# Splitting the key/value projection of an encoder block: a narrower front pass, and projection jobs inside the first attention half

## The chip, the cores and the metric

The kernel runs on all 8 cores of one Trainium2 chip. Each core takes a quarter of one of two sequences as its own 2048 tokens, computes keys and values of all 8192 tokens of that sequence itself, and exchanges nothing with the others. The metric is the device time of the slowest core in microseconds.

## The reference

One encoder block: a combined projection, two attentions in parallel, a gated mixer and a SwiGLU network.

```python
h   = RMSNorm(x)
z   = h @ w_in                 # aq ak av | bq bk bv | ga gb
o_a = GQA(qk-RMSNorm, 2-D axial rotary)(z_a)      # 8 query heads, 2 key/value heads of 64
o_b = DiffAttn(1-D rotary, learned lambda, subln)(z_b)   # 4 heads, two score maps each, values of 128
y   = sig(ga) * (o_a @ w_proj_a) + sig(gb) * (o_b @ w_proj_b)
x   = x + y @ w_out
x   = x + SwiGLU(RMSNorm(x))
out = RMSNorm_final(x)
```

x is 2 x 8192 x 1024, D_FF is 2816. Of the columns of w_in, 256 are the grouped-query keys and values ("A"), 1024 the differential keys and values ("B"), 1024 the queries of both, and 2048 the gates.

## The kernel before

The order on each engine is written out by hand, with semaphores between the engines. Tokens go in 64 tiles of 128 (NT), four tiles making a group (NG = 16 groups); NQ = 16 tiles are the core's own. The stages follow each other on each engine.

**Key/value pass** (kv_sp, kv_pool, kv_pe, kv_act, kv_dve; one iteration a tile). SyncE loads a tile xt of x; GpSimd multiplies it by the norm's gain (xg, L259); ScalarE squares it for the norm (L391); TensorE transposes it into PSUM (kv_pe_T, L327), ScalarE copies it out as xT (L384). TensorE multiplies it by Wkv, 8 chunks of 128 rows, each with 512 columns of B values (L365), 512 of B keys (L366) and 256 of A keys and values (L367). VectorE scales A (L477, L478) and turns the B keys by their rotary table (L486 to L493); ScalarE scales the B values (L445). For each group VectorE norms and turns the A keys (L500 to L521). Finished keys are transposed back on TensorE (L342, L345), copied by ScalarE (L410, L412) and stored to HBM by SyncE: kT_scr, vA_scr and vB_scr. A store waits in SyncE's queue for its data (L287), with the next loads of x behind it. The own tiles come first, and their xT stay on chip.

**Query/gate pass** (qg_*; one iteration an own tile): 16 matmuls of 512 columns for the queries (L622, L623) and 32 for the gates (L590), evicted by ScalarE through a Sigmoid (L645).

**Attention** (at_*; NSTEP = 2048 steps). A step is 128 keys against 512 queries for two score maps. TensorE makes scores two steps ahead into one of two PSUM buffers (L882 in the first half, the A heads; L886 and L887 in the second, the B heads), ScalarE takes exp of 128x1024 values into p_sb (L970), TensorE multiplies by the values (L927; L932, L933) and, every fourth step, sums p_sb over keys (L939; L944). 64 steps are a chunk; at its end VectorE copies the outputs out of PSUM (L1053, L1055), and TensorE's next value matmul waits for that. In the second half VectorE also adds up p_sb (L1068).

The order on TensorE within a step, from at_pe:

```python
while nxt < min(g + (4 if t == 0 else 3), NSTEP):
    at_pe_scores(pe, nxt)
    nxt += 1
...
pe.wait_ge(a.p, g + 1)
if st and ch >= 1:
    pe.wait_ge(a.oev, ch)
```

Mixer and feed-forward network (mix_*, ff_*) follow.

Of the kernel before, what the change touches and what calls it, by code (L numbers as in the profile page):

```python
# [9 lines left out]
F32 = mybir.dt.float32  # L10
# [5 lines left out]
S = 8192  # L16
# [66 lines left out]
def build_program():  # L83
# [7 lines left out]
    w_kv = din("w_kv", [D, 1280])  # L91
# [14 lines left out]
    vB_scr = nc.dram_tensor("vB_scr", [128, 64 * 512], BF16, kind="Internal")  # L106
    g_scr = nc.dram_tensor("g_scr", [NOWN, 2048], BF16, kind="Internal")
# [13 lines left out]
    with ExitStack() as es:  # L121
# [11 lines left out]
        lam_w = m.put("lam_w", [128, 128], F32)  # L133
        U1 = m.put("U1", [128, 8, NOWN], BF16)
# [16 lines left out]
        pT_ap = PS[1][:, 512:1024].bitcast(BF16)  # L151
        pKT_ap = PS[3][:, 512:1024].bitcast(BF16)
# [66 lines left out]
        xT_own = U2[:, 0:16384].rearrange("p (t c n) -> p t c n", t=16, c=8)
        Wq = U2[:, 16384:24576].rearrange("p (c n) -> p c n", c=8)  # L220
        U1f = U1[:].rearrange("p c n -> p (c n)")
        Wkv = U1f[:, 0:10240].rearrange("p (c n) -> p c n", c=8)
        kst = [U1f[:, 10240:12800].rearrange("p (b n) -> p b n", b=5), U1f[:, 12800:15360].rearrange("p (b n) -> p b n", b=5)]
        vstB = m.many(2, "vstB", [128, 4, 512], BF16)
        kv_end = m.off
        kx = [es.enter_context(nc.semaphore(f"k_xin{i}")) for i in range(5)]
        kt = [es.enter_context(nc.semaphore(f"k_tab{i}")) for i in range(3)]
        kko = [es.enter_context(nc.semaphore(f"k_kout{i}")) for i in range(2)]
        kvo = [es.enter_context(nc.semaphore(f"k_vout{i}")) for i in range(2)]
        k = Sems(nc, es, "k_", "w wq wg ones ssq lnx rsx xg xT xTe z vB zA vA kg sqA hsum hln hrs t2 postB u2 usum postA kT kTe gx")  # L230

        KT_SEQ = []
        for it in range(NT + 8):
            if it % 2 == 1 and 0 <= (it - 3) // 2 < NT // 2 and it >= 3:
                KT_SEQ.append((it, "B", (it - 3) // 2))
            if it % 4 == 0 and it >= 8 and (it - 8) // 4 < NG - 1:
                KT_SEQ.append((it, "A", (it - 8) // 4))
            if it == NT + 2:  # L240
                KT_SEQ.append((it, "A", NG - 1))

        def kt_place(kind, n):
            return [x[1:] for x in KT_SEQ].index((kind, n))

        def kv_xT(t):
            return xT_own[:, t] if t < NQ else k_xT[t % 3]

        def kv_pool(pool):
            for c0, c1 in ((0, 512), (512, 1024), (1024, 1280)):  # L250
                pool.dma_start(out=Wkv[:, :, c0:c1], in_=wview(w_kv)[:, :, c0:c1]).then_inc(k.w, 16)
            pool.wait_ge(c.gmix, 16)
            for it in range(NT + 5):
                t = it
                if t < NT:
                    pool.wait_ge(kx[t % 5], 16 * (t // 5 + 1))
                    if t >= 3:
                        pool.wait_ge(k.xT, t - 2)
                    pool.tensor_tensor(out=k_xg[t % 3][:], in0=k_xt[t % 5][:], in1=gmix_b, op=ALU.mult).then_inc(k.xg, 1)  # L259
                if 10 <= it < 18:  # L260
                    pool.dma_start(out=Wq[:, it - 10, :], in_=wview(w_q)[:, it - 10, :]).then_inc(k.wq, 16)
                if 20 <= it < 60 and it % 5 == 0:
                    pool.dma_start(out=Wg[:, it // 5 - 4, :], in_=wview(w_g)[:, it // 5 - 4, :]).then_inc(k.wg, 16)
                if it >= 8 and it % 4 == 0:
                    g = it // 4 - 2
# [1322 lines left out]
```

## Time and profile before

| | us |
|---|---|
| median of 3 runs | 3260.34 |
| lowest, highest of the runs | 3258.26, 3572.16 |
| the profiled execution | 3253.68 |
| its span, slowest core | 3252.6 |
| spans of the 8 cores | 3233.8 to 3252.6 |

The span runs from the first to the last instruction of the slowest core; all rows below are of that core, with times from the start of its span. In the busy time of TensorE (PE) matmuls overlap, and their ends are modelled.

### The profile page before, as it was taken

To read this page: it belongs to the slowest core of one execution; us is meant where nothing else is said; L and a number is where in the kernel's file an instruction comes from. 1 tells how busy PE (TensorE), PEld (TensorE's weight loads), DVE (VectorE), ACT (ScalarE), POOL (GpSimd) and SP (SyncE) were. 2 spreads that over 40 slices of the span, in tenths; PEclk is the share of its full clock that TensorE was granted. 3 is DMA by queue.
4 is the path that set the end of the run, shared out by engine and by line. 5 is a ranking of instruction groups with operands and counts; after the bars stand their busy time and mean duration, and the time that the engine had idled before them with its cause. 6 is when DMAs were issued, how large, how long until landed. Compare 5 with 4: busy or idle time off the path is not lost.

```text
span 3252.6 us, 66298 instructions; the slowest of 8 cores (3233.8 to 3252.6 us)
## 1 busy us (share of the span) xinstructions
PE 2878.2 (88%) x21351; PEld 1103.1 (34%) x21568; DVE 1422.4 (44%) x2235; ACT 2394.6 (74%) x2832; POOL 228.4 (7%) x154
## 2 busy tenths in 40 slices
PE   6888999777777777777899999999999999999999
PEld 3455544322222222222222222222222234444444
DVE  3666666000000001000377777777777777312212
ACT  4556645799999999999999999999999953311111
POOL 4445400000000000000000000000000000000000
PEclk9999999999999999999999999999999999999999
DMA  7666422312211111111311200020020037413212
GB/s 173 172 185 194 156 84 105 91 22 41 44 25 34 35 21 23 27 33 22 79 28 21 63 18 11 15 63 18 11 66 12 18 115 236 147 58 127 78 39 91
DMA packets 149707, 227.73 MB, mean 70 GB/s; under 512 B 71008, under 2 KB 109024, under 8 KB 145408
## 3 DMA queue, kind: packets, MB, share of 16 engines
q1 hardware_dynamic: 122464, 160.03, 15.8%
q0 software_dynamic: 26912, 63.44, 8.8%
q8 instruction: 188, 3.08, 0.4%
q14 instruction: 143, 1.17, 0.1%
HBM read 207.19 MB, written 68.16 MB: 85 GB/s over the span
## 4 chain that ended last, share of the span: by engine, by line
PE 51%; ACT 30%; issue 10%; DMA 5%; DVE 3%; ACTq 1%; SPq 0%; DVEq 0%; POOL 0%; POOLq 0%
ACT p_sb L970 28%; PE ps L886 6%; PE ps L932 5%; PE ps L1429 5%; PE ps L1412 5%; PE ps L1414 5%; PE ps L933 4%; PE ps L590 3%; PE ps L882 3%; DMA xt<-x_all 3%; PE ps L927 2%; PE ps L366 2%; PE ps L365 2%; PE ps L944 1%; PE ps L1210 1%
## 5 line engine op out<-in xcount | busy, mean ns | idle before, releaser
L970 ACT ACTIVATE p_sb<-ps 128x1024 bf16<-128x1024 f32 x2048 | 1934.2, 1027 | 101.3 <-PE ps L887 29.3
L1068 DVE TENSOR_TENSOR accL<-accL,p_sb 128x512 f32<-128x512 f32 x1008 | 696.7, 691 | 239.2 <-ACT p_sb L970 213.9
L882 PE MATMUL ps<-U,kTs 64*64 64x512 bf16 x4096 | 422.5, 397 | 214.0 <-ACT p_sb L970 186.7
L927 PE MATMUL ps<-p_sb,Vs 64*64 64x512 bf16 x4096 | 415.7, 379 | 18.9 <-DVE o_f L1055 18.9
L886 PE MATMUL ps<-U,kTs 64*128 64x512 bf16 x1024 | 388.0, 379 | 21.4 <-ACT p_sb L970 14.0
L933 PE MATMUL ps<-p_sb,Vs 128*128 128x512 bf16 x1024 | 388.1, 379 | 16.8 <-issue 11.6
L887 PE MATMUL ps<-U,kTs 64*128 64x512 bf16 x1024 | 395.5, 386 | 0.0
L932 PE MATMUL ps<-p_sb,Vs 128*128 128x512 bf16 x925 | 360.3, 389 | 0.4 <-ACT p_sb L970 0.3
L882 PEld LDWEIGHTS ps<-U,kTs 64*64 64x64 bf16 x4096 | 138.8, 103 | 607.4 <-issue 606.2
L1053 DVE COPY o_f<-ps 64x1024 f32<-64x1024 f32 x16 | 19.6, 1226 | 559.3 <-PE ps L927 559.3
L886 PEld LDWEIGHTS ps<-U,kTs 64*128 64x128 bf16 x1024 | 94.6, 92 | 427.7 <-issue 427.7
L1450 ACT ACTIVATE p4e<-ps 128x512 f32<-128x512 f32 x88 | 52.5, 597 | 241.5 <-PE ps L1414 241.5
L932 PEld LDWEIGHTS ps<-p_sb,Vs 128*128 128x128 bf16 x1024 | 98.2, 96 | 232.6 <-issue 230.7
L259 POOL TENSOR_TENSOR xg<-xt,vec_b 128x1024 bf16<-128x1024 f32 x64 | 154.0, 2421 | 203.7 <-DMA xt<-x_all 163.1
L1412 PE MATMUL ps<-U,Wgs 128*128 128x512 bf16 x690 | 164.9, 379 | 1.3 <-DVE U L1480 0.5
L1414 PE MATMUL ps<-U,Wus 128*128 128x512 bf16 x690 | 165.1, 379 | 0.7
L1480 DVE TENSOR_TENSOR U<-p4e,ps 128x512 bf16<-128x512 f32 x88 | 60.4, 688 | 235.9 <-ACT p4e L1450 235.9
L939 PE MATMUL ps<-p_sb,ones_b 128*32 128x512 bf16 x2048 | 159.0, 388 | 0.0
L1429 PE MATMUL ps<-Wd,U 128*128 128x512 bf16 x690 | 151.5, 379 | 4.4 <-DVE U L1480 3.7
L366 PE MATMUL ps<-U,xT 128*128 128x512 bf16 x376 | 147.8, 393 | 4.9 <-DVE t L488 2.2
L927 PEld LDWEIGHTS ps<-p_sb,Vs 64*64 64x64 bf16 x4096 | 140.4, 105 | 30.2 <-issue 24.9
L391 ACT ACTIVATE xjunk<-xt 128x1024 bf16<-128x1024 f32 x64 | 67.7, 1058 | 109.4 <-DMA xt<-x_all 109.4
(168 smaller groups left out, 2940.0 us busy)
## 6 DMA issues: line engine op xcount, KB each, us to landing
xt<-x_all SPq DMA_DIRECT2D x64, 512.0 KB, 6.9
r_f<-r_scr SPq DMA_DIRECT2D x32, 512.0 KB, 3.6
tab<-tab_all SPq DMA_DIRECT2D x20, 512.0 KB, 8.6
kT_scr<-U SPq DMA_DIRECT2D x16, 640.0 KB, 4.2
kTs<-kT_scr SPq DMA_DIRECT2D x5, 2048.0 KB, 7.9
Wgs<-wgate_scr POOLq DMA_DIRECT2D x10, 1024.0 KB, 6.1
Wus<-wup_scr POOLq DMA_DIRECT2D x10, 1024.0 KB, 8.3
vB_scr<-vstB SPq DMA_DIRECT2D x16, 512.0 KB, 9.1
```

The costliest lines, as they stand in the source:

```text
L366: pe.matmul(zkB, lhsT=xT[:, cc, :], rhs=Wkv[:, cc, 512:1024], start=(cc == 0), stop=(cc == 7))
L882: ins = pe.matmul(Sg[k0:k0 + 64, 512 * mp:512 * mp + 512], lhsT=kTs[sl][r0:r0 + 64, t * 128 + k0:t * 128 + k0 + 64], rhs=qT_all[r0:r0 + 64 ...
L886: pe.matmul(Sg[:, 0:512], lhsT=kTs[sl][0:64, t * 128:(t + 1) * 128], rhs=qT_all[0:64, u, cols], start=True, stop=True)
L887: pe.matmul(Sg[:, 512:1024], lhsT=kTs[sl][64:128, t * 128:(t + 1) * 128], rhs=qT_all[64:128, u, cols], start=True, stop=True).then_inc(a.s, 1)
L927: ins = pe.matmul(O_ap[o0:o0 + 64, 512 * mp:512 * mp + 512], lhsT=V3[r0:r0 + 64, t, 65 * mp:65 * mp + 64], rhs=P[r0:r0 + 64, 512 * mp:512 ...
L932: pe.matmul(O_ap[:, 0:512], lhsT=V3[:, t, :], rhs=P[:, 0:512], start=st, stop=sp_)
L933: pe.matmul(O_ap[:, 512:1024], lhsT=V3[:, t, :], rhs=P[:, 512:1024], start=st, stop=sp_).then_inc(a.pv, 1)
L970: act.activation(out=p_sb[g % NPB][:], in_=Sb[g % 2][:], func=AF.Exp, scale=0.125).then_inc(a.p, 1)
L1068: dve.tensor_tensor(out=acc[:], in0=acc[:], in1=P[:, 0:512], op=ALU.add).then_inc(a.acc, 1)
L1412: pe.matmul(GU[:, 0:512], lhsT=Wgs[i][:, cc, cols], rhs=h2T[:, cc, tk], start=(cc == 0), stop=(cc == 7))
L1414: ins = pe.matmul(GU[:, 512:1024], lhsT=Wus[i][:, cc, cols], rhs=h2T[:, cc, tk], start=(cc == 0), stop=(cc == 7))
L1429: ins = pe.matmul(Y[:, hf * 512:(hf + 1) * 512], lhsT=aT[:, kk, tt * 128:(tt + 1) * 128], rhs=Wd[:, kk, hf * 512:(hf + 1) * 512], start=(k ...
```

## The change

The pass over all tokens keeps only the A keys and values (256 columns, weights w_kva), and takes queries and gates with it: each group of four tiles now has one own tile, first of the four, so that the host orders x and the tables differently. Queries and gates of group g's own tile run two groups later (LAG = 2), spread over the four iterations. VectorE, not ScalarE, copies the transposed tile out of PSUM (kv_dve_xT). The transposed tiles are stored to HBM (xT_scr). There is one projection buffer for the queries and two for gates, four buffers for xt instead of five. All weights of queries and gates load in the first seven iterations, those of B in iterations 32 to 47.

The B keys and values are made in the first attention half. A tile is a job of four slots: every fourth step (t % 4 == 1) job_pe issues 8 matmuls of 256 columns, two slots for keys and two for values, into one PSUM region j_H; every sixteenth step job_pe_kT transposes the keys (t % 16 == 12). VectorE empties j_H (job_dve_k, job_dve_v, job_dve_kT), SyncE loads the transposed tile and table and stores results; keys and values of the first B head go on to their buffers group by group (at_load_part).

```diff
         def kv_pe(pe):
             pe.wait_ge(c.ident, 1)
             kv_pe_T(pe, 0)
...
+            for it in range(NIT):
+                G, r = it // 4, it % 4
+                g = G - LAG
+                if it + 1 < NT:
+                    kv_pe_T(pe, it + 1)
+                if it < NT:
+                    kv_pe_z(pe, it)
+                if r == 0 and 0 <= g < NQ:
+                    qg_pe_q(pe, g)
+                if r == 1 and 2 <= G < NG + 2:
+                    kv_pe_kT(pe, G - 2)
+                if r == 3 and 0 <= g - 1 < NQ:
+                    qg_pe_qT(pe, g - 1)
+                for n in GATES(it):
+                    qg_pe_gate(pe, n)
...
+        def kv_dve_xT(dve, t):
+            buf, sem, before = xT_place(t)
+            dve.wait_ge(k.xT, t + 1)
...
+            dve.tensor_copy(buf[:].rearrange("p c n -> p (c n)") if t % 4 else buf.rearrange("p c n -> p (c n)"), pT_ap).then_inc(k.xTe, 1)
...
+        def job_load(sp, jn):
+            if jn >= NT:
+                return
+            if jn >= 3:
+                sp.wait_ge(jb.z, 4 * (jn - 2))
+                sp.wait_ge(jb.zk, 2 * (jn - 2))
...
+            sp.dma_start(out=j_xT[jn % 3][:].rearrange("p c n -> p (c n)"), in_=xT_scr.ap()[jn * 128:(jn + 1) * 128, :]).then_inc(jx[jn % 3], 16)
...
+        def job_pe(pe, slot):
+
+            jn, i = slot // 4, slot % 4
+            if i == 0:
+                pe.wait_ge(jx[jn % 3], 32 * (jn // 3 + 1))
+                if jn >= 1:
+                    pe.wait_ge(jb.vB, 2 * jn)
+                else:
+                    pe.wait_ge(k.wb, 128)
+            elif i <= 2:
+                pe.wait_ge(jb.zk, 2 * jn + i)
+            else:
+                pe.wait_ge(jb.kTe, jn + 1)
+            c0 = 512 + 256 * i if i < 2 else 256 * (i - 2)
+            for cc in range(8):
+                ins = pe.matmul(j_H, lhsT=j_xT[jn % 3][:, cc, :], rhs=WkvB[:, cc, c0:c0 + 256], start=(cc == 0), stop=(cc == 7))
+            ins.then_inc(jb.z, 1)
...
+                if u < 4 and t % 4 == 1:
+                    job_pe(pe, g // 4)
+                if u < 4 and t % 16 == 12:
+                    job_pe_kT(pe, g // 16)
```

**TensorE, four steps of the first attention half.** Scores read U1 (the queries) and kTs, value matmuls p_sb and Vs, sums ones_b. Before:

```order
L882 MATMUL ps0<-U1_51,kTs0_96 64x512 x4
L927 MATMUL ps2<-p_sb4_104,Vs0_97 64x512 x4
L882 MATMUL ps1<-U1_51,kTs0_96 64x512 x4
L927 MATMUL ps2<-p_sb5_105,Vs0_97 64x512 x4
L882 MATMUL ps0<-U1_51,kTs0_96 64x512 x4
L927 MATMUL ps2<-p_sb6_106,Vs0_97 64x512 x4
L882 MATMUL ps1<-U1_51,kTs0_96 64x512 x4
L927 MATMUL ps2<-p_sb7_107,Vs0_97 64x512 x4
L939 MATMUL ps3<-p_sb4_104,ones_b_47 32x512 x2
```

And now, with jxT the reloaded tile and U2 the B weights:

```order
L872 MATMUL ps0<-U1_52,kTs0_99 64x512 x4
L944 MATMUL ps2<-p_sb0_103,Vs0_100 64x512 x4
L872 MATMUL ps1<-U1_52,kTs0_99 64x512 x4
L944 MATMUL ps2<-p_sb1_104,Vs0_100 64x512 x4
L916 MATMUL ps3<-U2_53,jxT0_125 128x256 x8
L872 MATMUL ps0<-U1_52,kTs0_99 64x512 x4
L944 MATMUL ps2<-p_sb2_105,Vs0_100 64x512 x4
L872 MATMUL ps1<-U1_52,kTs0_99 64x512 x4
L944 MATMUL ps2<-p_sb3_106,Vs0_100 64x512 x4
L960 MATMUL ps3<-p_sb0_103,ones_b_47 32x512 x2
```

The job's eight matmuls stand between the value matmul of one step and the scores of the next.

**VectorE, in the front.** ps is PSUM, xrs the norm's factors, tab the rotary tables, t and u temporaries. Before, a tile with the start of a group's key norm:

```order
L477 TENSOR_SCALAR zA0_70<-ps1,xrs_79 128x128
L478 TENSOR_SCALAR vstA0_86<-ps1,xrs_79 128x2x64
L486 SCALAR_TENSOR_TENSOR t1_68<-ps0,xrs_79,tab2_67 128x512
L487 SCALAR_TENSOR_TENSOR t2_69<-ps0,xrs_79,tab2_67 128x8x32
L488 SCALAR_TENSOR_TENSOR t2_69<-ps0,xrs_79,tab2_67 128x8x32
L493 TENSOR_TENSOR kpostB0_80<-t1_68,t2_69 128x512
L500 TENSOR_REDUCE hs_76<-sqA_75 128x8
```

And now, the iteration of a group that has half of the query work, and the start of the next:

```order
L569 COPY xT2_64<-ps1 128x1024
L582 TENSOR_SCALAR zA1_73<-ps1,xrs_51 128x128
L583 TENSOR_SCALAR vstA1_88<-ps1,xrs_51 128x2x64
L628 TENSOR_REDUCE q_hs_95<-q_sq_78 128x8
L619 SCALAR_TENSOR_TENSOR t1_70<-ps0,xrs_51,tabq1_69 128x512
L620 SCALAR_TENSOR_TENSOR t2_71<-ps0,xrs_51,tabq1_69 128x8x32
L621 SCALAR_TENSOR_TENSOR t2_71<-ps0,xrs_51,tabq1_69 128x8x32
L636 TENSOR_TENSOR qpostB1_84<-t1_70,t2_71 128x512
L569 COPY xT3_65<-ps1 128x1024
```

The B keys' chain has left every tile, the copy of the transposed tile has come to every tile, and the chain of the queries stands in two of four iterations.

**SyncE's queue, one group of the front.** Before:

```order
L297 DMA xt4_57<-x_all 128x1024
L297 DMA xt0_53<-x_all 128x1024
L297 DMA xt1_54<-x_all 128x1024
L284 DMA tab0_65<-tab_all 128x4x256
L311 DMA vA_scr<-vstA1_87 128x520
L313 DMA vB_scr<-vstB1_90 128x2048
L288 DMA kT_scr<-U1_51 640x1x512
L297 DMA xt2_55<-x_all 128x1024
```

And now:

```order
L344 DMA xt2_56<-x_all 128x1024
L322 DMA xT_scr<-U2_53 128x1024
L311 DMA tab0_66<-tab_all 128x4x128
L344 DMA xt3_57<-x_all 128x1024
L322 DMA xT_scr<-xT0_62 128x1024
L330 DMA kT_scr<-U2_53 128x512
L335 DMA g_scr<-gst0_89 128x1024
L344 DMA xt0_54<-x_all 128x1024
L322 DMA xT_scr<-xT1_63 128x1024
L317 DMA tabq0_68<-tab_all 128x256
L335 DMA g_scr<-gst1_90 128x1024
```

Three stores stood together behind four loads; now each load has one or more stores of other data between it and the next.

## Rows read from the trace of the kernel before

**Rows 1.** Windows; PE, PEld, DVE, ACT, POOL busy (count), PEclk, DMA share, GB/s.
```profile
0.00:50.00 50.00, 17.82 (x91) 9.46 (x93) 7.01 (x18) 14.52 (x23) 19.01 (x14) 0.97 0.93 208
50.00:415.00 365.00, 324.28 (x2221) 191.36 (x2259) 246.11 (x507) 211.62 (x357) 169.74 (x90) 0.96 0.58 171
415.00:597.00 182.00, 173.80 (x902) 83.28 (x920) 95.13 (x167) 86.93 (x121) 7.57 (x5) 1.00 0.25 91
597.00:1597.00 1000.00, 769.17 (x10245) 280.03 (x10246) 75.39 (x110) 970.14 (x1029) 13.24 (x16) 0.99 0.17 34
1597.00:2646.00 1049.00, 1012.67 (x5086) 268.72 (x5184) 798.69 (x1226) 970.35 (x1050) 4.14 (x6) 1.00 0.14 34
```

**Rows 2.** Timeline of TensorE, key/value tiles: start, us, engine, line, operation.
```profile
252.76 0.38 PE L366 MATMUL ps<-U,xT 128*128 128x512 bf16 x1
...
252.97 0.27 PE L367 MATMUL ps<-U,xT 128*128 128x256 bf16 x1
...
253.08 0.38 PE L365 MATMUL ps<-U,xT 128*128 128x512 bf16 x1
...
253.30 0.38 PE L366 MATMUL ps<-U,xT 128*128 128x512 bf16 x1
...
254.07 0.61 PE L327 MATMUL ps<-ident_b,xg 128*128 128x128 bf16 x8
...
254.52 0.38 PE L365 MATMUL ps<-U,xT 128*128 128x512 bf16 x1
```

**Rows 3.** Chain of work that ended last, gates: start, us, what.
```profile
565.05 6.91 PE ps L590 x32
```

**Rows 4.** Groups by line, VectorE: busy us, mean ns, idle before.
```profile
L477 DVE TENSOR_SCALAR zA<-ps,xrs 128x128 f32<-128x128 f32 x64 | 22.1, 346 | 72.8 <-PE ps L367 70.8 <-POOL kg L271 1.7 <-issue 0.2
L486 DVE SCALAR_TENSOR_TENSOR t<-ps,xrs,tab 128x512 f32<-128x512 f32 x64 | 47.4, 740 | 0.0
L487 DVE SCALAR_TENSOR_TENSOR t<-ps,xrs,tab 128x256 f32<-128x256 f32 x64 | 30.3, 473 | 0.0
L720 DVE TENSOR_TENSOR kpostB<-t,t 128x512 bf16<-128x512 f32 x16 | 11.1, 692 | 2.8 <-DVE t L713 2.8
L1090 DVE COPY o_f<-ps 128x1024 f32<-128x1024 f32 x16 | 19.6, 1224 | 1.2 <-issue 0.4 <-PE ps L933 0.4
```

**Rows 5.** The same view, ScalarE.
```profile
L970 ACT ACTIVATE p_sb<-ps 128x1024 bf16<-128x1024 f32 x2048 | 1934.2, 1027 | 101.3 <-PE ps L887 29.3 <-DVE accL L1068 25.3 <-PE ps L927 10.8
L391 ACT ACTIVATE xjunk<-xt 128x1024 bf16<-128x1024 f32 x64 | 67.7, 1058 | 109.4 <-DMA xt<-x_all 109.4
L384 ACT ACTIVATE xT<-ps 128x1024 bf16<-128x1024 bf16 x48 | 48.7, 1014 | 37.1 <-PE ps L327 36.7
L645 ACT ACTIVATE vstB<-ps,xrs 128x512 bf16<-128x512 f32 x64 | 43.5, 688 | 45.5 <-PE ps L590 45.5
L645 ACT ACT_TABLE_LOAD x5 | 6.4, 1283 | 0.8 <-PE ps L590 0.8
```

**Rows 6.** SyncE's waits in 30 to 600 us, and a DMA issue: median us to landing.
```profile
SPq L287 <- ACT U L412: 289.3, 16, 25.6
...
xt<-x_all SPq DMA_DIRECT2D x64, 512.0 KB, 6.9
```

**Rows 7.** Timeline of TensorE, first attention half.
```profile
1052.07 0.41 PE L882 MATMUL ps<-U,kTs 64*64 64x512 bf16 x4 [0.29 <-ACT p_sb L970]
1052.29 0.41 PE L927 MATMUL ps<-p_sb,Vs 64*64 64x512 bf16 x4
1052.63 0.62 PE L939 MATMUL ps<-p_sb,ones_b 128*32 128x512 bf16 x8
1053.17 0.41 PE L882 MATMUL ps<-U,kTs 64*64 64x512 bf16 x4
```

**Rows 8.** Timeline at the end of the first chunk.
```profile
654.50 8.65 ACT L970 ACTIVATE p_sb<-ps 128x1024 bf16<-128x1024 f32 x9
...
663.98 8.50 ACT L970 ACTIVATE p_sb<-ps 128x1024 bf16<-128x1024 f32 x9 [0.83 <-PE ps L927]
```

More of the change, by code:

```diff
@@ L228, in build_program @@
+        kxo = [es.enter_context(nc.semaphore(f"k_xTout{i}")) for i in range(4)]
+        kxw = [es.enter_context(nc.semaphore(f"k_xTown{i}")) for i in range(4)]
         kko = [es.enter_context(nc.semaphore(f"k_kout{i}")) for i in range(2)]
         kvo = [es.enter_context(nc.semaphore(f"k_vout{i}")) for i in range(2)]
[L230 to L241, printed above, removed]
@@ L249, in kv_pool, with xT_place, GATES @@
+        def xT_place(t):
+            if t % 4 == 0:
+                return xTo[t // 4 % 4], kxw[t // 4 % 4], t // 16
+            n = t - t // 4 - 1
+            return k_xT[n % 4], kxo[n % 4], n // 4
+        def GATES(it):
+            g, r = it // 4 - LAG, it % 4
+            if not 0 <= g < NQ:
+                return []
+            return [4 * g + b for b in ([], [0], [1, 2], [3])[r]]
         def kv_pool(pool):
-            for c0, c1 in ((0, 512), (512, 1024), (1024, 1280)):
-                pool.dma_start(out=Wkv[:, :, c0:c1], in_=wview(w_kv)[:, :, c0:c1]).then_inc(k.w, 16)
+            pool.dma_start(out=WkvA, in_=wview(w_kva)).then_inc(k.wa, 16)
@@ new lines, in kv_pe_kT, with qg_pe_q @@
+        def kv_pe_kT(pe, g):
+            pe.wait_ge(k.postA, g + 1)
+            if g >= 2:
+                pe.wait_ge(q.qTe, g - 1)
+            elif g >= 1:
+                pe.wait_ge(k.kTe, g)
+            for jj in range(4):
+                ins = pe.transpose(pKT_ap[:, jj * 128:(jj + 1) * 128], k_postA[g % 2][:, jj, :], ident[:])
+            ins.then_inc(k.kT, 1)
+        def qg_pe_q(pe, g):
+            xT, _, _ = xT_place(4 * g)
+            if g == 0:
+                pe.wait_ge(k.wq, 64)
+            else:
+                pe.wait_ge(q.sq, g)
+                pe.wait_ge(q.tA, g)
+                pe.wait_ge(q.tB, g)
+            for cc in range(8):
+                pe.matmul(q_Z[:, 0:512], lhsT=xT[:, cc, :], rhs=Wq[:, cc, 0:512], start=(cc == 0), stop=(cc == 7))
+                ins = pe.matmul(q_Z[:, 512:1024], lhsT=xT[:, cc, :], rhs=Wq[:, cc, 512:1024], start=(cc == 0), stop=(cc == 7))
+            ins.then_inc(q.z, 1)
@@ L763, in build_program, with after_front @@
+        def after_front(e):
+            e.wait_ge(q.qTe, NQ)
+            e.wait_ge(q.gst, 4 * NQ)
+            e.wait_ge(k.kTe, NG)
+            e.wait_ge(q.postA, NQ)
+            e.wait_ge(q.tA, NQ)
+            for i in range(4):
+                e.wait_ge(qout[i], 16 * 8)
         m = SbufMap(nc, stage_off)
```

973 lines of the change are left out of this document (471 added, 502 removed).

## The prediction, made blind

> **What bounds the kernel now.** I read the busy time by stage first. In it the kernel falls into a front pass (0 to 597 us), a grouped-query attention half (597 to 1597), a differential attention half (1597 to 2646) and the mixer and feed-forward tail [rows 1]. The reader is to see that the bound changes with the stage. In the front TensorE is busiest, 324 of 365 and then 174 of 182 us. In the first attention half ScalarE is, 970 of 1000, while VectorE has 75 us of work and TensorE 769. In the second half TensorE has 1013 of 1049. So the change takes TensorE work out of a stage that TensorE bounds and puts it into one that ScalarE bounds.
>
> **Front, TensorE.** A key/value tile is 8 chunks of 512+512+256 columns. The timeline shows one such triple every 0.54 us, and the last, 256 wide, takes 0.11 of it [rows 2]. The differential part is therefore 8 x 0.43 = 3.4 us a tile, 64 x 3.4 = 220 us in all, that leaves the front. Eight transposes of a tile take 0.45 us up to the next matmul [rows 2]. A 512-column matmul of the gates takes 6.91/32 = 0.216 us [rows 3].
> In the new front a group is four tiles, the queries and gates of one own tile among them: transposes 4 x 0.45 = 1.8, keys/values 32 x 0.11 = 3.5, queries 16 x 0.216 = 3.5, gates 32 x 0.216 = 6.9, twelve small transposes at 0.056 = 0.7. Sum 16.4 us.
>
> **Front, the other engines, for the same group.** VectorE now also copies the transposed tile out of PSUM. No row shows that copy; the nearest VectorE one is 128x1024 f32 out of PSUM, 1224 ns, and ScalarE needs 1014 ns for the copy itself [rows 4, 5]. I take 1.22, as it is the same engine and element count: 4.9 us. Two scalings a tile, 8 x 0.35 = 2.8. The key norm and rotary chain is a reduction, an addition and a multiplication (0.69 each, as 512-wide ones) and six of 256 or 128 elements, under 0.47 each and priced at 0.33: 4.0. Queries: 2 x (0.74 + 2 x 0.47) + 4 x 0.69 = 6.1 [rows 4]. Sum 17.8 by durations. But operations without a wait start about 0.07 us before the one ahead ends, so some 16.5.
> ScalarE: squares 4 x 1.25, gates 4 x 0.69, two 512-wide squares 1.3, copies 1.6, six tiny ones 1.5, and two table loads of 1.28, since the gates' Sigmoid now alternates with Ln and Exp in every group [rows 5]. Sum 14.8.
> DMA: a group moves x 2.1 MB, the stored transposed tiles 1.05, gates 0.52, tables 0.39, keys and values 0.26, 4.3 MB. The front moved 171 GB/s at a 0.58 share [rows 1], so 295 when full: 14.7 us.
> Four resources thus lie between 14.7 and 16.5 us. A sum so balanced isn't reached. I take 17.5, an allowance of my own of some 6%. The ends are 16.4 (TensorE alone) and 20.3: where the engines run in step, each of the four iterations lasts as long as its dearest engine, 4.8 (queries) + 5.1 (ScalarE with table load) + 4.8 (two gates) + 4.6 (key norm) = 19.3, and 5% on top.
>
> The copy is where the Trainium skill speaks against my price. In "VectorE: DVE Perf Modes", section "The perf-mode tier table (the rule you actually need)", a tensor_copy with a PSUM operand may run at up to 2x, and that holds for 16-bit data. No row here shows it. Half the element time would make it roughly 0.7 us, an estimate from that page, VectorE's group 2 us shorter, and the end at 20.3 less likely.
>
> **Front, the queue of loads.** SyncE spent 289 us waiting for ScalarE's key copy ahead of storing it [rows 6]. The x loads stand behind that in the queue. An x tile lands 6.9 us after issue [rows 6]. Now the key store, the value store and the two gate stores wait for work that is two iterations (9 us) ahead of the load's first reader, so a 6.9 us landing just fits. I count no stall, and keep it in the 17.5.
>
> **Front, start and end.** WkvA is 1 MB instead of 5, but queries' and gates' weights (4.2 and 8.4 MB) now all load at the start, and the first gate waits for them. By then 13.6 MB of weights, 1.8 of vectors, 17 tiles of x, 10 stored ones and tables must move, 27.5 MB. At the 208 GB/s of the first 50 us [rows 1] it is 132 us; at the full 295, 93. I take 110, in between, as casting loads are part of it alone. After the first gate: 14 groups x 17.5 = 245. Two groups with queries and gates alone are 11 + 11 = 22, closing transfers 6. So attention starts at 110 + 245 + 22 + 6 = 383 instead of 597. Gain: 214 us.
>
> **Attention, first half.** ScalarE runs one exp of 1024 columns after the other: nine span 8.65 us, one of them lasting 1.03, so (8.65 - 1.03)/8 = 0.953 a step [rows 8, 5]. The change adds a job of 8 x 0.11 = 0.88 us on every fourth step, 256 in all, and 4 transposes on every sixteenth. What of it can be seen? On TensorE, scores start 0.21 us before the value matmuls, which take 0.21 to issue; the sums take 0.54 [rows 7]. A step issues 0.43, four steps 1.7 + 0.5 = 2.3 of 3.81 us. The job makes it 3.2. There is room.
> The burst is what matters. Scores for exp g+1 start once exp g-1 ends and have 0.953 - 0.41 = 0.54 us to spare. The step with a job lasts 0.43 + 0.88 = 1.31 us, 0.36 beyond 0.953. So the next scores are 0.36 late, under 0.54: hidden. It is hidden by 0.18 us only; a job dearer by that much would cost its excess 256 times.
> At a chunk's start it isn't hidden. TensorE waits for VectorE's copy of the outputs, then issues values 0 and 1, and then the scores for an exp that had been idle 0.83 us in the row, with the value matmuls named as its releaser [rows 8]. The job of step 1 now stands ahead of these scores: 15 x 0.88 = 13 us. The transposes at step 12 make the job at 13 wait for a VectorE copy of 512 columns (0.3 to 0.7 us plus the way there and back). Bounds 0 to 0.15 us a time, 64 times; I take 5 us in all. VectorE's own jobs are two chains of rotary operations of about 1.6 us, two scalings and a copy, some 5 us of 15.2 a tile: hidden by its idleness. SyncE's twelve job transfers a chunk are 4 times 0.3 MB in 61 us: 20 to 40 GB/s on a 0.17 share [rows 1]. The half grows by 18 us; bounds 5 and 60.
>
> Here a rule is weighed as well. By busy time four steps have 4 x 0.769 = 3.08 us, with the job and its transposes 4.02, over 3.81: the half would grow by 256 x 0.21 = 54 us. The rows of issue say it overstates, since matmuls overlap. "Trainium Kernel Development and Optimization", section "Performance Expectations", says just that: busy matmul time is a poor metric since matmuls are pipelined. By that rule, 18; without it, 54. The trace agrees: value matmuls start at 1052.29 while the scores of 1052.07 run on to 1052.48 [rows 7].
>
> **Second half and tail.** Their code is the same. The 4 MB load at the border moves a little later, and head 0's keys arrive in parts during the first half. I count 0.
>
> **The sum.** The profiled execution took 3253.7 us, its span 3252.6: 3253.7 - 214 + 18 = 3058. The median of the three runs is 6.7 above that execution, so 3065.
>
> **Rivals.**
> (a) A front in step. VectorE with 16.5 us and new waits every iteration makes groups last 20.3 us, or the bytes go at 208 GB/s, 4.3/0.208 = 20.7. For it: late x loads held ScalarE's squares for 109 us before [rows 5], and SyncE now issues 14 transfers a group. Against: every new wait leaves an engine an iteration of room. 14 x 2.8 = 39 us more, and 22 more at the start: 3104 to 3126.
> (b) A better front: full bandwidth at the start and 16.4 us a group, 17 + 15 us less: 3033, and 3020 with the jobs at their lower bound.
> (c) Jobs partly seen: each job costs 0.3 us beyond the slack. 256 x 0.3 = 77: 3142.
> (d) Slower than before. In the first half, TensorE's in-order queue puts the whole job, and the wait for VectorE to empty the one PSUM bank the jobs share, ahead of the next scores: 0.88 + about 0.5 = 1.4 us a job, 358 us in place of the 18: 3405. It decides from 214/256 = 0.84 us a job upwards. For it: one bank for all jobs. Against: the previous job is 3.8 us old when the next comes, and VectorE is idle 92% of that half [rows 1].
> (e) No change: the job seen in full but no wait, 0.88 x 256 = 225 in place of the 18: 3272.
>
> **How the numbers follow.** The forecast, front and jobs within 30 us of my sum, 0.55; (a) 0.25; (b) 0.08; (c) 0.06; (e) 0.03; (d) 0.03. The range 3020 to 3150 holds the forecast, (a), (b) and most of (c). About 2% is what a measurement of this kernel can tell from no change; faster by more means below 3195. Faster 0.93, same 0.04, slower 0.03.
>
> **What would show it.** First exp near 383 us; a front group of 17 to 18 us with TensorE above 90% busy; first gate near 110; the exps at 0.953 us a step with no idle time at steps 6, 10 and so on, and about 0.9 us more at each chunk's start; the second half at 1049 us. I'm wrong if the exp row's idle time in the first half grows beyond 60 us, or if VectorE or the x loads, and not TensorE, end most waits of the front.

## The result, and the profile after

In some executions the cores of one die show a lower granted clock and take longer; all times and ratios here are of the others. The new kernel stands to the kernel before as 0.985 (95% interval 0.9829 to 0.9871). It took 3207.7 and 3209.92 us, against 3258.26 and 3260.34 before; the profiled one is the 3209.92, with a span of 3208.9. The change gains 1.5%, less than the 2% from which the prediction calls it faster, where 6% was forecast: 3065, in a range of 3020 to 3150. The prediction was wrong.

The stages show where. Busy time by window of the new kernel, in the columns of [rows 1]:

```profile
0.00:50.00 50.00, 14.01 (x88) 10.27 (x88) 7.76 (x20) 9.83 (x17) 22.55 (x20) 0.83 1.02 217
50.00:99.00 49.00, 19.83 (x108) 12.30 (x109) 17.53 (x35) 10.50 (x23) 21.14 (x12) 0.60 0.95 211
99.00:382.00 283.00, 237.42 (x1657) 142.75 (x1656) 242.24 (x422) 178.52 (x314) 152.20 (x84) 0.94 0.70 202
416.00:1550.00 1134.00, 1010.77 (x12552) 470.95 (x12548) 344.82 (x815) 973.31 (x1028) 13.23 (x16) 0.99 0.28 62
```

The first exp now starts at 415.83 us, not at 597.46: a gain of 181.6 (214 forecast). From there to VectorE's first copy into accL, where the second half begins, it takes 1132.8 us instead of 998.7: a loss of 134.1 (18 forecast). ScalarE's work in it is what it was, 973 us beside 970 in [rows 1]; the stage is longer by its idle time. The rest is 3.7 us longer. So the miss of 152 us against my own sum of 3058 is 33 us of front, 116 of first half and 4 of the rest.

**The first half.** ScalarE's exps between 420 and 1540 us, as a group (busy us, mean ns, idle before), and under it those of the kernel before between 600 and 1590:

```profile
L991 ACT ACTIVATE p_sb<-ps 128x1024 bf16<-128x1024 f32 x1016 | 962.0, 1028 | 158.0 <-PE ps L872 153.4 <-issue 0.4
L970 ACT ACTIVATE p_sb<-ps 128x1024 bf16<-128x1024 f32 x1020 | 962.1, 1029 | 28.6 <-PE ps L927 10.8 <-PE ps L882 7.0
```

An exp lasts what it did, but of 158 us of idle time, where there were 29, 153 wait for scores. The timeline, start and length in us, shows one such wait (L872 scores, L944 values, L916 the job, L960 sums):

```profile
899.95 0.41 PE L872 MATMUL ps<-U,kTs 64*64 64x512 bf16 x4 [0.29 <-ACT p_sb L991]
...
900.17 0.41 PE L944 MATMUL ps<-p_sb,Vs 64*64 64x512 bf16 x4
...
900.51 1.05 PE L916 MATMUL ps<-U,jxT 128*128 128x256 bf16 x8
...
901.49 0.41 PE L872 MATMUL ps<-U,kTs 64*64 64x512 bf16 x4
...
901.94 0.39 PE L872 MATMUL ps<-U,kTs 64*64 64x512 bf16 x4
...
903.29 0.41 PE L872 MATMUL ps<-U,kTs 64*64 64x512 bf16 x4 [0.20 <-ACT p_sb L991]
```

And the exps one by one, each from a window of its own:

```profile
898.79 1.02 ACT L991 ACTIVATE p_sb<-ps 128x1024 bf16<-128x1024 f32 x1
899.69 1.03 ACT L991 ACTIVATE p_sb<-ps 128x1024 bf16<-128x1024 f32 x1
900.60 1.04 ACT L991 ACTIVATE p_sb<-ps 128x1024 bf16<-128x1024 f32 x1
902.12 1.02 ACT L991 ACTIVATE p_sb<-ps 128x1024 bf16<-128x1024 f32 x1 [0.48 <-PE ps L872]
```

Exps follow each other in 0.90 us, each starting 0.12 before the last one ends, until one has to wait. Scores start 0.14 us after the end of the exp that frees their buffer (899.95, after 898.79 + 1.02 = 899.81), and feed an exp no sooner than 0.63 us after their start (902.12 after 901.49): their own 0.41, and 0.22 to get there. Exp, 0.14 and 0.63 are the round of one buffer, 1.80 us; with two buffers that is an exp every 0.90, as fast as ScalarE goes by itself (0.92, from 902.12 to 903.04, with scores in store), and nothing is left over. Scores on time, at 899.95, could feed an exp at 900.58, and it starts at 900.60: 0.02 us to spare. The scores behind the job were due at 900.72 + 0.14 = 900.86 and came at 901.49, 0.63 late. Their exp starts 1.52 us after the one ahead of it, 0.62 more than 0.90: the delay is passed on whole. The row's idle time is 0.48, because without the wait the two would have overlapped.

Not all of that is new. In [rows 7], before the change, the step with the sums takes 1.10 us from scores to scores (1052.07 to 1053.17), and the exps show what it costs:

```profile
1052.72 1.04 ACT L970 ACTIVATE p_sb<-ps 128x1024 bf16<-128x1024 f32 x1
1053.81 1.02 ACT L970 ACTIVATE p_sb<-ps 128x1024 bf16<-128x1024 f32 x1
```

They start 1.09 us apart. So one exp of four was 0.18 late already, and four of them took 3.81 us. Now four take 4.25 (897.87, the start of the exp ahead of those shown, to 902.12), and the sums no longer delay anything: behind the job, scores stand ready for two exps (901.49 and 901.94), and the scores after the sums have to wait for an exp again (903.29). The job thus costs 0.44 us net, and 256 times that is 112 us. Set side by side by cycles of four exps, the two traces put 11 us more into the 64 cycles with key transposes and 12 into the 16 at chunk starts.

**The front.** Its first gate comes at 99.3 us (110 forecast). A group (from one kg of GpSimd to the next) then takes 21.0 us, the mean of 13, not 17.5. Between 99 and 382 us TensorE is busy 237 of 283 us and VectorE 242 (windows above). The longest waits of that stretch (total us, times, longest):

```profile
POOL kg L293 <- DVE zA L582: 139.8, 13, 30.0
...
PE ps L396 <- POOL xg L279: 31.1, 13, 3.5
```

And VectorE's groups in it (busy us, mean ns, idle before):

```profile
L652 DVE TENSOR_TENSOR qpostA<-uq,q_hs 128x512 bf16<-128x512 f32 x13 | 47.0, 3612 | 0.0
L569 DVE COPY xT<-ps 128x1024 bf16<-128x1024 bf16 x40 | 27.4, 684 | 25.5 <-PE ps L396 25.5
L614 DVE TENSOR_TENSOR U<-u,hs 128x512 bf16<-128x512 f32 x13 | 22.1, 1697 | 19.2 <-ACT hs L497 19.2
L636 DVE TENSOR_TENSOR qpostB<-t,t 128x512 bf16<-128x512 f32 x13 | 18.6, 1429 | 2.2 <-DVE t L621 2.1
```

L652, L614 and L636 are tensor-tensor operations of 512 elements with both inputs in SBUF. Their kind took 692 ns before (L720 in [rows 4]). Here the first takes 3612 on average. The excess, 2.9 + 1.0 + 0.7 us, is 4.7 us in each group. What they meet stands in the timeline:

```profile
193.84 1.27 POOL L293 TENSOR_TENSOR kg<-zA,vec_b 128x512 f32<-128x512 f32 x1 [7.74 <-DVE zA L582]
195.07 2.35 POOL L279 TENSOR_TENSOR xg<-xt,vec_b 128x1024 bf16<-128x1024 f32 x1
197.38 2.81 POOL L279 TENSOR_TENSOR xg<-xt,vec_b 128x1024 bf16<-128x1024 f32 x1
200.14 2.81 POOL L279 TENSOR_TENSOR xg<-xt,vec_b 128x1024 bf16<-128x1024 f32 x1
```

```profile
196.51 1.45 DVE L614 TENSOR_TENSOR U<-u,hs 128x512 bf16<-128x512 f32 x1 [2.62 <-ACT hs L497]
197.88 2.85 DVE L652 TENSOR_TENSOR qpostA<-uq,q_hs 128x512 bf16<-128x512 f32 x1
```

GpSimd waits 7.74 us for VectorE's zA ahead of its multiplication kg, then makes up for it with three x tiles in a row, ending at 197.42, 200.19 and 202.95. VectorE's two operations end at 197.96 and 200.73, each some 0.5 us after one of those ends. The Trainium skill, "SBUF — State Buffer", section "Who interferes with whom", says that a VectorE instruction with two SBUF inputs contends with a GpSimd instruction that reads SBUF, that the ports they share are an exclusive lock, and that the order of issue decides who is blocked. These rows agree: 0.69 us of work takes 1.45 and 2.85, and GpSimd's second and third tile take 2.81 where the first takes 2.35.

### The profile page after: what moved, and what is told of

The parts are those of the page before. It is cut to its first block, busy times and chain, and to the rows that moved or that the text cites. A ratio compares the mean times of both kernels' runs of the same rounds, so it can differ in the third digit from the quotient of the medians.

```text
span 3208.9 us, 70513 instructions; the slowest of 8 cores (3193.8 to 3208.9 us)
## 1 busy us (share of the span) xinstructions
PE 2920.5 (91%) x22592; PEld 1187.8 (37%) x22592; DVE 1628.5 (51%) x2759; ACT 2304.7 (72%) x2718; POOL 229.6 (7%) x164
## 4 chain that ended last, share of the span: by engine, by line
PE 65%; ACT 14%; issue 10%; DVE 4%; DMA 3%; POOL 1%; ACTq 1%; SPq 0%; DVEq 0%; POOLq 0%
ACT p_sb L991 13%; PE ps L876 9%; PE ps L949 8%; PE ps L916 8%; PE ps L872 7%; PE ps L950 5%; PE ps L1493 5%; PE ps L1476 5%; PE ps L1478 5%; PE ps L944 3%; PE ps L440 2%; PE ps L965 2%; DMA Wg<-w_g 1%; PE ps L1274 1%; POOL xg L279 1%
## 5 line engine op out<-in xcount | busy, mean ns | idle before, releaser
L872 PE MATMUL ps<-U,kTs 64*64 64x512 bf16 x4096 | 418.6, 395 | 103.9 <-ACT p_sb L991 98.7
L944 PE MATMUL ps<-p_sb,Vs 64*64 64x512 bf16 x4096 | 410.5, 381 | 12.5 <-DVE o_f L1117 12.1
L949 PE MATMUL ps<-p_sb,Vs 128*128 128x512 bf16 x1024 | 399.8, 390 | 1.6 <-DVE o_f L1117 1.2
L950 PE MATMUL ps<-p_sb,Vs 128*128 128x512 bf16 x1024 | 389.1, 380 | 0.0
L872 PEld LDWEIGHTS ps<-U,kTs 64*64 64x64 bf16 x4096 | 136.3, 104 | 389.4 <-issue 359.1
L916 PE MATMUL ps<-U,jxT 128*128 128x256 bf16 x2048 | 273.4, 278 | 7.5 <-DVE U L1068 3.2
L1090 DVE SCALAR_TENSOR_TENSOR jt<-ps,xrs,jtab 128x256 f32<-128x256 f32 x128 | 62.0, 484 | 372.1 <-PE ps L916 372.1
L916 PEld LDWEIGHTS ps<-U,jxT 128*128 128x128 bf16 x2048 | 182.4, 99 | 109.5 <-issue 89.7
L1078 DVE TENSOR_SCALAR U<-ps,xrs 128x256 bf16<-128x256 f32 x128 | 61.9, 484 | 249.3 <-PE ps L916 249.3
L279 POOL TENSOR_TENSOR xg<-xt,vec_b 128x1024 bf16<-128x1024 f32 x64 | 158.1, 2484 | 29.3 <-DMA xt<-x_all 23.8
L960 PE MATMUL ps<-p_sb,ones_b 128*32 128x512 bf16 x2048 | 157.9, 385 | 0.0
```

The source lines that it names most:

```text
L872: ins = pe.matmul(Sg[k0:k0 + 64, 512 * mp:512 * mp + 512], lhsT=kTs[sl][r0:r0 + 64, t * 128 + k0:t * 128 + k0 + 64], rhs=qT_all[r0:r0 + 64 ...
L916: ins = pe.matmul(j_H, lhsT=j_xT[jn % 3][:, cc, :], rhs=WkvB[:, cc, c0:c0 + 256], start=(cc == 0), stop=(cc == 7))
L944: ins = pe.matmul(O_ap[o0:o0 + 64, 512 * mp:512 * mp + 512], lhsT=V3[r0:r0 + 64, t, 65 * mp:65 * mp + 64], rhs=P[r0:r0 + 64, 512 * mp:512 ...
L949: pe.matmul(O_ap[:, 0:512], lhsT=V3[:, t, :], rhs=P[:, 0:512], start=st, stop=sp_)
L950: pe.matmul(O_ap[:, 512:1024], lhsT=V3[:, t, :], rhs=P[:, 512:1024], start=st, stop=sp_).then_inc(a.pv, 1)
```

## The experiments

Times of a half below run from the first exp to the first copy into accL (998.7 before, 1132.8 after). For the first half two reasons stood against each other: the burst of matmuls delays the scores behind it (A), or the jobs' hand-over to VectorE through their one PSUM region stops TensorE (B). For the front it was GpSimd's place for kg, and what it does to VectorE.

**e2_one_matmul.** One matmul a job, with every wait, transfer and VectorE operation kept; seven eighths of the differential keys' and values' sums are left out.

```diff
-            for cc in range(8):
-                ins = pe.matmul(j_H, lhsT=j_xT[jn % 3][:, cc, :], rhs=WkvB[:, cc, c0:c0 + 256], start=(cc == 0), stop=(cc == 7))
+            ins = pe.matmul(j_H, lhsT=j_xT[jn % 3][:, 0, :], rhs=WkvB[:, 0, c0:c0 + 256], start=True, stop=True)
```

> Each job slot issues one matmul of the eight (so the differential keys and values are of one chunk of the model dimension alone); VectorE's reads of PSUM, the transposes, the waits and the transfers are all as in the changed kernel. Theory A (burst length): ScalarE's idle time outside the chunk starts is gone, the half lasts 1000-1015 us, the kernel about 3080-3095. Theory B (VectorE in PSUM, or the semaphore round trips of the slots): the half stays above 1100.

Measured: 3103.44 us, half 1017.6, just above the band of A (1000 to 1015) and far below that of B. With the hand-over whole, only 19 of the 134 us are left. B falls: waits, the key transposes, VectorE's work and the transfers together cost about those 19. The new kernel's own row of the jobs agrees; TensorE is idle 7.5 us in all ahead of their 2048 matmuls:

```profile
L916 PE MATMUL ps<-U,jxT 128*128 128x256 bf16 x2048 | 273.4, 278 | 7.5 <-DVE U L1068 3.2
```

**e3_twelve_matmuls.** Twelve matmuls a job; chunks 0 to 3 are multiplied twice.

```diff
-            for cc in range(8):
-                ins = pe.matmul(j_H, lhsT=j_xT[jn % 3][:, cc, :], rhs=WkvB[:, cc, c0:c0 + 256], start=(cc == 0), stop=(cc == 7))
+            for n, cc in enumerate((0, 1, 2, 3, 0, 1, 2, 3, 4, 5, 6, 7)):
+                ins = pe.matmul(j_H, lhsT=j_xT[jn % 3][:, cc, :], rhs=WkvB[:, cc, c0:c0 + 256], start=(n == 0), stop=(n == 11))
```

> Each job slot issues twelve matmuls, four of the chunks twice (so these are counted twice in the differential keys and values). Theory A: the four more add 4 x 0.107 = 0.43 us to a burst that is already beyond the room, so all of it is seen: 256 x 0.43 = 110 us, the half goes from 1134 to about 1240, the kernel to about 3320. Theory B with total throughput as the limit: TensorE still has room over four steps (3.6 of 4.25 us), so the half grows by under 30 us.

Measured: 3328.22 us, half 1249.0. The four added matmuls cost (1249.0 - 1132.8)/256 = 0.454 us a job, 0.113 each, the full duration of a 256-column matmul [rows 2]. Nothing of them is hidden.

**e5_four_matmuls.** Four matmuls a job in one burst; half of each sum is left out.

```diff
-            for cc in range(8):
-                ins = pe.matmul(j_H, lhsT=j_xT[jn % 3][:, cc, :], rhs=WkvB[:, cc, c0:c0 + 256], start=(cc == 0), stop=(cc == 7))
+            for cc in range(4):
+                ins = pe.matmul(j_H, lhsT=j_xT[jn % 3][:, cc, :], rhs=WkvB[:, cc, c0:c0 + 256], start=(cc == 0), stop=(cc == 3))
```

> Each job slot issues four matmuls of the eight, in one burst at step 1 (the differential keys and values are of half the model dimension). The cut in halves gave back 26 us, not 110. Theory A1 (a burst has room of about 0.63 us, but every change between packed and full-width matmuls costs 0.11 us, so that three bursts in four steps leave TensorE behind for good): a single burst of 0.65 us with free steps behind it is hidden, no idle time beyond 0.1 us in a steady stretch, the half 1015-1030 us, the kernel 3090-3110. Theory A2 (any burst of 0.5 us ahead of the scores costs ScalarE about what the half burst of the cut kernel cost, 0.2 us): the half 1055-1070.

Measured: 3123.43 us, half 1037.4. That is between the two bands that I had set for it, so it chooses neither. Its timeline:

```profile
925.82 0.41 PE L872 MATMUL ps<-U,kTs 64*64 64x512 bf16 x4
...
926.70 0.41 PE L872 MATMUL ps<-U,kTs 64*64 64x512 bf16 x4 [0.25 <-ACT p_sb L991]
...
927.26 0.61 PE L916 MATMUL ps<-U,jxT 128*128 128x256 bf16 x4
927.80 0.41 PE L872 MATMUL ps<-U,kTs 64*64 64x512 bf16 x4
...
928.53 0.41 PE L872 MATMUL ps<-U,kTs 64*64 64x512 bf16 x4
...
929.63 0.41 PE L872 MATMUL ps<-U,kTs 64*64 64x512 bf16 x4
```

The step with this job takes 1.10 us from scores to scores, as the one with the sums does, and the four steps take 3.81 (0.88, 1.10, 0.73, 1.10), what they took before the change. A second burst of that length, two steps from the first, costs nothing more. The times of the half agree on where cost begins: a line through 8 and 12 matmuls reaches the 1017.6 of one matmul at n = 4.0. The half at n = 4 itself is 20 us above that; by the trace 16 of these lie in the 64 cycles with key transposes and the rest at chunk starts.

**e1_split_job.** The whole job, in two pieces of four matmuls at two steps.

```diff
-            for cc in range(8):
+            for cc in range(4 * half, 4 * half + 4):
...
-                if u < 4 and t % 4 == 1:
-                    job_pe(pe, g // 4)
+                if u < 4 and t % 4 in (1, 2):
+                    job_pe(pe, g // 4, t % 4 - 1)
```

> Each job slot of the first attention half is cut into two bursts of four matmuls, one behind the value matmul of step 1 and one behind that of step 2 of every four; the work is the same. Theory A (the burst, about 1 us ahead of the next scores, is longer than the little room the two-buffer score loop leaves): a burst of about 0.55 us is no longer than the key sums' 0.54 us, which the loop carries already, so the 0.48 us of idle time of ScalarE in every four steps go, the half falls from 1134 to 1015-1030 us, the kernel to 3095-3110. Theory B (what delays ScalarE is VectorE reading the same PSUM, or the jobs' total work): nothing is taken away, so the half stays near 1134 and the kernel near 3209.

Measured: ratio 0.9766 (0.9751 to 0.9782), median 3183.7 us, half 1103.1. It recovers 30 us of the 134, not the 100 and more that I had expected from pieces that fit. Two pieces aren't one piece twice: they stand at neighbouring steps, with the sums at the next. The scores ahead of the sums and the two that follow in its timeline:

```profile
1004.84 0.41 PE L872 MATMUL ps<-U,kTs 64*64 64x512 bf16 x4
...
1005.94 0.41 PE L872 MATMUL ps<-U,kTs 64*64 64x512 bf16 x4
...
1006.64 0.41 PE L872 MATMUL ps<-U,kTs 64*64 64x512 bf16 x4
```

The step with the sums takes 1.10 us from scores to scores, the free one 0.70. Their sum, 1.80, is the round of one buffer worked out above: the free step can't be shorter.

**e7_split_and_kg** (e1 and e4 together) and **e6_three_pieces_kg** (pieces of 3, 3 and 2 matmuls at steps 0, 1 and 2, or 4 and 4 where the key transposes come before; e4's edit too):

```diff
-            for cc in range(8):
+            cuts = (0, 3, 6, 8) if i < 3 else (0, 0, 4, 8)
+            for cc in range(cuts[r], cuts[r + 1]):
...
-                if u < 4 and t % 4 == 1:
-                    job_pe(pe, g // 4)
+                if u < 4 and t % 4 < 3:
+                    job_pe(pe, g // 4, t % 4)
```

> Slots cut into pieces of 3, 3 and 2 matmuls at steps 0, 1 and 2 (the fourth slot of a tile in halves at steps 1 and 2), with GpSimd's key multiplication two tiles later as before. Theory A1: TensorE's time of four steps is 1.8 for scores and values, 0.65 for the sums and 0.54 + 0.54 + 0.43 for the pieces, 3.96 us against ScalarE's 3.81, so about 0.15 us of every four steps is seen, and the half lasts 1055-1075; with attention starting at 384 the kernel comes to 3095-3120. Theory A2 (only the length of the longest burst counts): half 1015-1030, kernel 3070-3085. Should switching cost more than 0.11 us, it is no better than the halves: half above 1100.

> The job cut in halves and GpSimd's key multiplication two tiles later, together. The two act in different stages and should add: 3183.7 + 3179.0 - 3209 = about 3153. If they were the same loss seen twice, it would stay near 3179.

Measured: e6 0.9657 (0.9641 to 0.9673), 3149.56 us, half 1101.3; e7 0.9668 (0.9652 to 0.9684), 3152.08 us, half 1100.1. The two edits of e7 add up, as expected; three pieces are no better than two, the case that I had named but not forecast for e6. TensorE in e7 (L918 is half a job, L947 values, L963 sums):

```profile
962.24 0.41 PE L872 MATMUL ps<-U,kTs 64*64 64x512 bf16 x4
962.45 0.41 PE L947 MATMUL ps<-p_sb,Vs 64*64 64x512 bf16 x4
962.80 0.61 PE L918 MATMUL ps<-U,jxT 128*128 128x256 bf16 x4
963.34 0.41 PE L872 MATMUL ps<-U,kTs 64*64 64x512 bf16 x4
963.58 0.39 PE L947 MATMUL ps<-p_sb,Vs 64*64 64x512 bf16 x4
963.90 0.61 PE L918 MATMUL ps<-U,jxT 128*128 128x256 bf16 x4
964.44 0.41 PE L872 MATMUL ps<-U,kTs 64*64 64x512 bf16 x4
...
965.00 0.61 PE L963 MATMUL ps<-p_sb,ones_b 128*32 128x512 bf16 x8
965.54 0.41 PE L872 MATMUL ps<-U,kTs 64*64 64x512 bf16 x4
...
966.42 0.41 PE L872 MATMUL ps<-U,kTs 64*64 64x512 bf16 x4
```

A step with a piece or with the sums lasts 1.10 us from scores to scores (962.24, 963.34, 964.44, 965.54), without an idle stretch: TensorE can't keep the 0.90 of the exps. The free step that follows can't make up for it, since it takes 0.70 (e1's rows). Three of 1.10 and one of 0.70 are 4.0 us for four steps, against 3.81 before: 0.19 a cycle. e7's half loses 101 us. Every fourth cycle has the key transposes in place of the free step, and the one shown takes 4.18 (962.24 to 966.42). By cycles of four exps, the traces put 50 of the 101 us into the 176 plain cycles, 36 into the 64 with key transposes and 16 into the 16 at chunk starts. The plain ones are 0.28 longer on average, more than 0.19, since some at fixed places of a chunk take about 4.3; what these wait for stays open.

Why 1.10: the four matmuls of a piece need 4 x 0.11 = 0.44 but 0.54 pass to the scores, and values to the piece are 0.32 where values to scores are 0.21. That is 0.1 us at each change between the scores' 64 x 64 tiles and a 128 x 128 or 128 x 32 one. The Trainium skill, "TensorEngine Tiling (Array Packing)", section "Key Properties", says that changing the tiling mode drains the engine; the rows agree, with about 0.1 us a change, though no run changes the tiling and nothing else. Pieces multiply the changes.

**e4_kg_later.** GpSimd multiplies kg two iterations later in its order.

```diff
-                if 5 <= it < NT + 4 and it % 4 == 1:
+                if 7 <= it and it % 4 == 3:
                     g = it // 4 - 1
```

> In GpSimd's queue of the front the multiplication of a group's keys by their gain stands two tiles later, behind the multiplications of x that the transposes wait for. Theory C (in the front GpSimd waits for VectorE at that place, then runs three x tiles in a row, which TensorE waits for and which hold VectorE's operations with two SBUF inputs, 3.6 in place of 0.69 us for one of them): groups fall from 21 us to 18-19.5, attention starts at 375-395 instead of 416, the kernel at 3170-3190. Theory D (the front is bound by the late x tiles or by DMA): the start of attention stays within 5 us of 416.

Measured: ratio 0.9762 (0.974 to 0.9784), median 3178.8 us, first exp at 383.94, groups of 18.6 us; the half unchanged, 1132.0. One change in GpSimd's order brings the first exp 32 us forward and the kernel 30 us down. Of 99 to 352 us, its windows row, and VectorE's costliest tensor-tensor operation:

```profile
99.00:352.00 253.00, 229.54 (x1665) 139.77 (x1664) 239.95 (x421) 179.64 (x315) 156.53 (x84) 0.98 0.78 226
```

```profile
L636 DVE TENSOR_TENSOR qpostB<-t,t 128x512 bf16<-128x512 f32 x13 | 30.3, 2333 | 2.2 <-DVE t L621 2.1
```

GpSimd waits for zA 66.5 us where it waited 139.8, but VectorE is busy 240 of 253 us, and its operations are still held.

**e8_half_xg.** e4 with GpSimd multiplying only 512 of 1024 columns; the other half of x is left out, and ones stand in its place.

```diff
-                    pool.tensor_tensor(out=k_xg[t % 3][:], in0=k_xt[t % 4][:], in1=gmix_b, op=ALU.mult).then_inc(k.xg, 1)
+                    pool.tensor_tensor(out=k_xg[t % 3][:, 0:512], in0=k_xt[t % 4][:, 0:512], in1=gmix_b[:, 0:512], op=ALU.mult).then_inc(k.xg, 1)
```

> On the kernel with the later key multiplication: GpSimd multiplies only the first 512 of the 1024 columns of x by the gain (the others are the constant one, in all that follows from them). Theory C2 (VectorE bounds the front, and what makes it too long is that its operations with two SBUF inputs wait for a running GpSimd operation): its 2.3, 2.2 and 1.7 us operations fall to 1.0-1.5, the groups from 18.3 to 16.5-17.2 us, and attention starts at 360-370 in place of 384. Rival D2 (TensorE or DMA bound the groups, the held operations are covered): start within 4 us of 384.

Measured: 3160.61 us, first exp at 363.43, groups of 16.8 us; half 1133.2. VectorE's own work is the same, and yet:

```profile
99.00:352.00 253.00, 244.36 (x1767) 146.91 (x1768) 214.35 (x454) 194.36 (x339) 97.93 (x86) 0.99 0.86 241
```

```profile
L638 DVE TENSOR_TENSOR qpostB<-t,t 128x512 bf16<-128x512 f32 x15 | 11.9, 794 | 2.5 <-DVE t L623 2.4
```

The held operation falls from 2333 to 794 ns. VectorE is down to 214 us, TensorE is busy 244 of 253, and a group takes close to the 16.4 of its work. The edit shortens GpSimd's own work too, but that isn't what TensorE waited for in e4. Ahead of its transposes (e4, then e8, 99 to 352 us) it waited for VectorE's copies, not for xg:

```profile
L396 PE MATMUL ps<-ident_b,xg 128*128 128x128 bf16 x424 | 33.1, 222 | 21.0 <-DVE xT L569 13.1 <-DVE U L569 7.9
L398 PE MATMUL ps<-ident_b,xg 128*128 128x128 bf16 x424 | 32.3, 219 | 0.7 <-DVE xT L571 0.7
```

So it is GpSimd's reading that stretched VectorE's work, and this that bounded e4's front.

## Why the prediction was wrong, point by point

**The step that failed** stands under "Attention, first half": "Scores for exp g+1 start once exp g-1 ends and have 0.953 - 0.41 = 0.54 us to spare", and from it "0.36 late, under 0.54: hidden". Measured: 0.02 us to spare and 0.63 late. The room left out the way from an exp's end to the scores (0.14) and from the scores to the exp (0.22), and that an exp starts 0.12 before the last one ends. It also took the mean of 0.953 for ScalarE's own pace, where exps follow each other in 0.90 and one of four was already late by the sums. The step's length, 0.43 + 0.88 = 1.31, left out a switch of tiles before and after the job and is 0.22 + 0.34 + 0.98 = 1.54. Part of this was in the rows ahead of me: in [rows 7] the sums come 0.34 after the values, where the values come 0.22 after the scores; the sums, worth two passes of 0.216, take 0.54; and the step is 1.10 long, more than 0.953 without any job. I had even written that a job dearer by 0.18 us would cost its excess 256 times. The errors turned 0.18 of cover into 0.62 of delay, of which the sums had cost 0.18 before. The term was sized at 18 us and measured 134.

**The busy-time rule** (+54) was nearer than my 18, but for a reason it doesn't give: e2, e5 and e3 show no cost up to a burst as long as the sums' and the full cost beyond it, not a sum of work. The order of the work, not its amount, decided.

**Chunk starts**, 15 x 0.88 = 13 us: right at some. One new start (after the copy of the outputs, which ends the wait at 909.82), and the window of its job:

```profile
910.76 1.89 PE L916 MATMUL ps<-U,jxT 128*128 128x256 bf16 x8
912.58 0.64 PE L872 MATMUL ps<-U,kTs 64*64 64x512 bf16 x4
...
913.44 1.02 ACT L991 ACTIVATE p_sb<-ps 128x1024 bf16<-128x1024 f32 x1 [3.15 <-PE ps L872]
```

```profile
910.70:912.60 1.90, 1.90 (x16) 1.07 (x12) 0.00 (x0) 0.00 (x0) 0.00 (x0) 0.50 0.01 4
```

The idle time is 3.15 us where it was 0.83 [rows 8]. The job takes 1.82 up to the scores here, 0.98 elsewhere: the granted clock was 0.50, the level of 1.2 GHz, behind waits of TensorE of 0.50 and 0.81 us. By the trace the clock fell so at seven of the 15 starts, with 2.5 to 3.2 us of idle time. At the other eight, behind the same waits of TensorE, it stayed full and the idle time was 1.6 to 1.8 us, 0.8 to 0.9 more than before, close to the 0.88 forecast. In the kernel before, the clock fell at three starts. The forecast had no clock in it.

**Front, the group**: 17.5 forecast, 21.0 measured, 49 us over 14 groups. TensorE's sum of 16.4 was sound, as e8's 16.8 shows. VectorE's was not: it missed 4.7 us a group of operations held by GpSimd's. The sum treated GpSimd as no party, though it had 152 us of work in this stretch, and the front isn't bounded by TensorE but by VectorE and the order of kg. The size is that of rival (a), 20.3. Of its causes the bytes weren't it, since e4 and e8 moved the same at 226 and 241 GB/s; VectorE was, but through held operations and the place of kg, not through a wait at each iteration. ScalarE's squares were priced at 1.25 where [rows 5] has 1.06; nothing hangs on it.

**The copy out of PSUM** was priced at 1.22 us and takes 0.68. By the rule from the Trainium skill, "VectorE: DVE Perf Modes", section "The perf-mode tier table (the rule you actually need)", the prediction's estimate was 0.7; the trace agrees, and I should have taken it. The error hid part of the held time.

**Front, loads**: no stall by the queue of SyncE was forecast, and GpSimd waits for x only 23.8 us in all, ahead of the first gate. **Start and end**: first gate 99.3 for 110, and 22.8 for 28 us behind the last group; together 16 us better than forecast.

**Second half and tail**: 0 forecast, 3.7 us measured.

**The rivals.** The jobs came out between (c), 77 us above my sum, and (e), 207 above it: 116. The front came out near (a)'s size, 33 us above the sum. The front's miss alone would have stayed inside the range (3065 + 33 = 3098), that of the jobs alone would have left it (3181). (d), slower by a hand-over that stops TensorE, is excluded by e2. The first sign of being wrong came: the exps' idle time grew by 129 us, more than 60. Of the second only a part did: VectorE ended the longest waits of the front (GpSimd's), but not most of them.

## What to carry to other kernels

Where two engines hand two buffers to and fro, work out the spare time of one round from the timeline, from end to start on both sides, before putting anything between; busy shares say nothing of it: here TensorE was busy 769 of 1000 us [rows 1] and had next to no room in a step. Take the pace from steps that wait for nothing, not from a mean that holds a wait. Cut inserted work to fit that room only if the changes of matmul tiling which the cuts add fit too. And when work moves onto VectorE, look at what GpSimd reads at that time: moving GpSimd's one multiplication was worth 30 us, where the whole change had gained 50.

## What the runs showed that I had not expected

- Scores to exp 0.22 us and exp to scores 0.14 us, on top of the work: 0.36 of the 1.80 us in the round of a buffer.
- Before the change one exp of four was 0.18 us late by the sums; a second burst as long as theirs, two steps away, added nothing to the plain cycles (e5); with a third they took 4.0 us instead of 3.81 (e7).
- Behind waits of 0.50 and 0.81 us at a chunk's start the granted clock was 0.50, and eight matmuls of 256 columns took 1.82 us, not 0.98; at eight of 15 starts with the same waits it stayed full.
- A change of matmul tiling costs about 0.1 us (0.32 to 0.34 instead of 0.21 before the job; 0.98 for 8 x 0.11 behind it).
- A VectorE operation with two SBUF inputs, 0.69 us alone, took 3.6 us on average (L652) beside GpSimd's multiplications of 2.5 us.
- Ahead of the first gate the granted clock was 0.83 and then 0.60, with TensorE busy 14 of 50 and 20 of 49 us; behind it the clock was 0.94 (first fence). Before, it was 0.97 from the start [rows 1].
- The best version run, e6 at 0.9657 (e7's interval overlaps it), gains over twice what the change does, with the same work.
